# Ring slots by longest-unused order, and the first output pieces queued earlier

## The chip, the cores and the metric

The kernel runs on one core of a Trainium2 chip. The metric is the device time of one execution in microseconds, taken as the median of several runs. TensorE is called PE here, VectorE DVE, ScalarE ACT, GpSimd POOL and SyncE SP; SP issues nearly all loads.

## The reference, cut to what matters

One decoder layer on 256 tokens with a model width of 2048, in float32:

```python
x = x + 0.5 * swiglu_ffn(rmsnorm(x, ffn1_norm), ffn1_w_in, ffn1_w_out)
proj = rmsnorm(x, mix_norm) @ w_in                     # q, k, v of two head groups, forget gates
mixed = concat(dilated_attention(...), forgetting_attention(...))
x = x + mixed @ w_out
x = x + 0.5 * swiglu_ffn(rmsnorm(x, ffn2_norm), ffn2_w_in, ffn2_w_out)

def swiglu_ffn(x, w_in, w_out):
    gate, up = split(x @ w_in, 2)                      # D_FF = 5504 columns each
    return (silu(gate) * up) @ w_out
```

Nearly all of the time goes into products of 256 tokens with weight matrices that are read from HBM once.

## The kernel before

**Weights.** A weight tile arrives from HBM in float32 and is split in two parts of reduced precision: ACT copies it to `whi` (the high part), DVE subtracts to get `wlo` (the low part), and PE adds three products per tile (high x high, high x low, low x high). The unit of this work is a half: 128 x 1024 weights, or 128 x 768 in the narrow last unit. Halves are numbered h = 0 to 859 over the whole kernel, and each engine goes through them in that order. Three counters carry the order: `weights_hi` (ACT's splits), `weights_lo` (DVE's) and `weights_used` (PE has finished the half).

**The ring.** The two parts of a half lie in one of four slots of `whi` and `wlo`. In units 1 to 9 of each FFN there is a fifth slot, `fifth`, which lies over raw slot 1 (lines 247 and 248). `ring_slot(h)` (lines 119 to 125) gives the slot as h mod 4, or in those units as the distance from the start of unit 1, mod 5. `RING_LAST[h]` is the half that had the slot before; ACT may split h only after PE has finished that one (lines 993 and 994). The distance h - RING_LAST[h] is 4 or 5 inside a stage. Where the two rules meet it is not: the first four halves of unit 10 of FFN 1 (h 232 to 235) have distances 1, 6, 6, 6, those of unit 10 of FFN 2 (h 726 to 729) 4, 4, 3, 8, and those of unit 1 of FFN 2 (h 510 to 513) 2, 2, 6, 6.

**FFN input.** The 5504 columns are done in 11 units of 512 (unit 10: 384). Unit 0 is 16 plain halves. A later unit has 24 halves: six k tiles plainly, as GA, GB, GC for the gate and UA, UB, UC for the up part, and ten k tiles in five pairs by a seven-product scheme whose products are named T1, B11, B21, T2, T3, B22, T4 (lines 44 to 47). Its order on PE is T1, the fifth pair of T1 and B11, B11, GA, GB, B21, T2, GC, T3, B22, UA, T4, UB, UC (lines 754 to 775). T1, T2, T3 and T4 are made from sums of loaded pieces: DVE makes T1 and T3 (`sum_t1`, `sum_t3`), and T2 and T4 come, in most units, from a DMA of POOL that adds a piece to the sum (`add_piece`, lines 592 to 597). In DVE's program the sums for the next unit's T1 stand between UB's and UC's splits (lines 1645 to 1650), and the previous unit's SwiGLU products (`swiglu`) between the splits of B11 and GA (line 1609). For T1 of unit 1, ACT also waits until DVE has split all of unit 0 (lines 1146 and 1147), since the fifth slot lies over a raw slot of that unit.

**FFN output.** Two passes, each over 43 k tiles as 22 pieces of 1 MB (pairs of k tiles): plain halves from k 16 on, and four groups of four k tiles in the same scheme. Pass 0 begins with the plain halves k 16 to 21, then T1 and B11 of group 0, then k 22. The first pieces are in order pair 8 (k 16, 17), pair 9 (k 18, 19), pairs 0 and 1 (group 0), pair 10 (k 20, 21), pair 11.

**Loads.** Loaded pieces go to raw slots: 0 to 5, and smaller ones for the plain pieces of units. `raw_slot(n)` names the slot; before a load SP waits until the slot's last piece has been split (`wait_free`, lines 438 to 452), and as SP's queue is in order, everything behind waits too. In unit 10 the pieces UA, UB and UC wait for GA, GB and GC to be split; the output pieces follow behind UC (lines 542 to 547). Pieces 0 and 1 take raw slots 2 and 0 (held until B11 and B21 are split, the latter released with T4's first split), pieces 2 and 3 slots 3 and 4 (B12, B22), piece 4 (pair 10) slot 1. When unit 10 is split, POOL reloads x, 2 MB (`x_again`, line 601).

## Time and profile before

| | |
|---|---|
| median of 3 runs | 1764.94 us (1764.66 to 1767.88) |
| the profiled execution | 1766.37 us, span 1764.6 us |
| busy share of the span | PE 99%, LDWEIGHTS 82%, DVE 83%, ACT 63%, POOL 5% |
| loaded and stored by DMA | 405.03 MB, 230 GB/s over the span |
| granted TensorE clock | 1.00 over the span |

The span runs from the first to the last instruction. A row of a timeline gives the start, the duration, the engine, the line, what is written and read, and in brackets the idle time before it and what ended that. A row with x2 or more stands for several instructions in a row. A matmul's record is longer than the step from one matmul to the next, so successive records overlap.

### The profile page before, as it was taken

To read this page: it belongs to the slowest core of one execution; us is meant where nothing else is said; L and a number is where in the kernel's file an instruction comes from. 1 tells how busy PE (TensorE), PEld (TensorE's weight loads), DVE (VectorE), ACT (ScalarE), POOL (GpSimd) and SP (SyncE) were. 2 spreads that over 40 slices of the span, in tenths; PEclk is the share of its full clock that TensorE was granted. 3 is DMA by queue.
4 is the path that set the end of the run, shared out by engine and by line. 5 is a ranking of instruction groups with operands and counts; after the bars stand their busy time and mean duration, and the time that the engine had idled before them with its cause. 6 is when DMAs were issued, how large, how long until landed. Compare 5 with 4: busy or idle time off the path is not lost.

```text
span 1764.6 us, 21435 instructions
## 1 busy us (share of the span) xinstructions
PE 1747.3 (99%) x7976; PEld 1449.7 (82%) x7976; DVE 1472.9 (83%) x1778; ACT 1103.4 (63%) x1461; POOL 94.9 (5%) x111
## 2 busy tenths in 40 slices
PE   9999999999999999999999999999999999999999
PEld 7888888888878888888888888788888888877887
DVE  7999899997899998575655655889999898899998
ACT  7676667666666666454544554667766676566665
POOL 0000100000000001100000000000000000000000
DMA  9898889986655556555455557699999897764762
GB/s 378 255 295 271 259 263 262 279 265 176 248 215 190 204 214 209 185 185 186 156 184 167 167 170 271 227 268 266 275 278 280 274 277 212 238 205 167 255 217 89
DMA packets 168327, 405.03 MB, mean 230 GB/s; under 512 B 9016, under 2 KB 18000, under 8 KB 162848
## 3 DMA queue, kind: packets, MB, share of 16 engines
q1 hardware_dynamic: 154208, 342.03, 53.7%
q0 software_dynamic: 12896, 59.67, 17.0%
q10 hardware_dynamic: 1120, 1.97, 0.3%
q8 instruction: 64, 1.05, 0.2%
q14 instruction: 39, 0.32, 0.0%
HBM read 351.57 MB, written 5.79 MB: 203 GB/s over the span
## 4 chain that ended last, share of the span: by engine, by line
PE 91%; DVE 4%; DMA 3%; ACT 1%; issue 1%; SPq 0%; ACTq 0%; DVEq 0%
PE bank L692 8%; PE bank L694 8%; PE bank L693 8%; PE bank L719 7%; PE bank L721 7%; PE bank L720 7%; PE bank L653 7%; PE bank L655 7%; PE bank L654 6%; PE bank L799 5%; PE bank L801 5%; PE bank L800 5%; PE bank L825 3%; PE bank L826 3%; PE bank L827 3%; DMA raw<-ffn_w_out 2%
## 5 line engine op out<-in xcount | busy, mean ns | idle before, releaser
L1356 DVE TENSOR_TENSOR wlo<-raw,whi 128x1024 fp32r<-128x1024 f32 (+1 forms) x466 | 559.1, 1207 | 179.1 <-ACT whi L995 173.4
L995 ACT ACTIVATE whi<-raw 128x1024 fp32r<-128x1024 f32 (+1 forms) x466 | 485.7, 1046 | 301.5 <-PE bank L655 184.0
L719 PE MATMUL bank<-whi,xs 128*128 128x512 f32 (+1 forms) x528 | 205.5, 389 | 4.6 <-DVE wlo L1356 3.6
L721 PE MATMUL bank<-whi,xs 128*128 128x512 f32 (+1 forms) x528 | 203.2, 385 | 0.0
L720 PE MATMUL bank<-wlo,xs 128*128 128x512 f32 (+1 forms) x528 | 202.9, 384 | 0.0
L799 PE MATMUL bank<-whi,aw_hi 128*128 128x512 f32 x420 | 165.0, 393 | 3.8 <-DVE wlo L1356 3.8
L801 PE MATMUL bank<-whi,aw_lo 128*128 128x512 f32 x420 | 163.7, 390 | 0.0
L800 PE MATMUL bank<-wlo,aw_hi 128*128 128x512 f32 x420 | 163.5, 389 | 0.0
L653 PE MATMUL bank<-whi,xs 128*128 128x512 f32 x384 | 155.1, 404 | 0.4 <-DVE wlo L1356 0.4
L655 PE MATMUL bank<-whi,xs 128*128 128x512 f32 x384 | 150.1, 391 | 0.0
L654 PE MATMUL bank<-wlo,xs 128*128 128x512 f32 x384 | 149.5, 389 | 0.0
L995 ACT ACTIVATE whi<-tsum 128x1024 fp32r<-128x1024 f32 (+1 forms) x96 | 96.6, 1032 | 55.3 <-DMA tmini<-minis 20.1
L1356 DVE TENSOR_TENSOR wlo<-tsum,whi 128x1024 fp32r<-128x1024 f32 (+1 forms) x96 | 111.1, 1185 | 12.6 <-ACT whi L995 12.5
L1220 ACT ACTIVATE whi<-raw 128x1024 fp32r<-128x1024 f32 x80 | 84.7, 1058 | 58.8 <-PE bank L801 29.4
L719 PEld LDWEIGHTS bank<-whi,xs 128*128 128x128 f32 x528 | 99.1, 188 | 26.4 <-ACT p1s L1163 2.9
L692 PE MATMUL bank<-whi,xs 128*128 128x512 f32 (+1 forms) x312 | 119.4, 383 | 0.0
L693 PE MATMUL bank<-wlo,xs 128*128 128x512 f32 (+1 forms) x312 | 119.3, 382 | 0.0
L694 PE MATMUL bank<-whi,xs 128*128 128x512 f32 (+1 forms) x312 | 119.3, 382 | 0.0
L721 PEld LDWEIGHTS bank<-whi,xs 128*128 128x128 f32 x528 | 99.1, 188 | 19.1
L720 PEld LDWEIGHTS bank<-wlo,xs 128*128 128x128 f32 x528 | 99.2, 188 | 18.0
L692 PE MATMUL bank<-whi,sf 128*128 128x512 f32 (+1 forms) x260 | 99.8, 384 | 3.1 <-DVE wlo L1356 3.1
L693 PE MATMUL bank<-wlo,sf 128*128 128x512 f32 (+1 forms) x260 | 99.4, 382 | 0.0
(257 smaller groups left out, 3541.1 us busy)
## 6 DMA issues: line engine op xcount, KB each, us to landing
raw<-ffn_w_in SPq DMA_DIRECT2D x86, 1024.0 KB, 6.9
raw<-ffn_w_out SPq DMA_DIRECT2D x84, 1024.0 KB, 6.5
raw<-w_in SPq DMA_DIRECT2D x48, 1024.0 KB, 5.0
raw<-ffn_w_in SPq DMA_DIRECT2D x75, 512.0 KB, 7.4
tsum<-raw POOLq DMA_DIRECT2D x35, 1024.0 KB, 7.8
minis<-ffn_w_in SPq DMA_DIRECT2D x72, 256.0 KB, 7.7
last_plain<-ffn_w_in SPq DMA_DIRECT2D x36, 512.0 KB, 9.3
raw<-w_out SPq DMA_DIRECT2D x16, 1024.0 KB, 5.0
```

Source lines behind the costliest of these rows:

```text
L653: mm(banks[b][:, 0:w], stationary[:, k, 0, tok], hi, start=k == 0, stop=False, skip_group_check=True)
L654: mm(banks[b][:, 0:w], stationary[:, k, 0, tok], lo, start=False, stop=False, skip_group_check=True)
L655: last = mm(banks[b][:, 0:w], stationary[:, k, 1, tok], hi, start=False, stop=k == k_total - 1, skip_group_check=True)
L692: mm(bank_out[:, 0:w], st_hi, hi, start=start, stop=False, skip_group_check=True)
L693: mm(bank_out[:, 0:w], st_hi, lo, start=False, stop=False, skip_group_check=True)
L694: return mm(bank_out[:, 0:w], st_lo, hi, start=False, stop=stop, skip_group_check=True)
L719: mm(banks[b][:, 0:w], xs[:, k + i, 0, tok], hi, start=starts[b] and k + i == 0, stop=False, skip_group_check=True)
L720: mm(banks[b][:, 0:w], xs[:, k + i, 0, tok], lo, start=False, stop=False, skip_group_check=True)
L721: last = mm(banks[b][:, 0:w], xs[:, k + i, 1, tok], hi, start=False, stop=k + i == last_k, skip_group_check=True)
L799: mm(bank_out[:], st_hi, hi, start=i == 0, stop=False, skip_group_check=True)
L995: A(hi_of(h)[:, 0:n_el], src, ACT.Copy).then_inc(weights_hi, 1)
L1356: V.tensor_tensor(lo_of(h)[:, 0:n_el], src, hi_of(h)[:, 0:n_el].bitcast(f32), ALU.subtract).then_inc(weights_lo, 1)
```

## The change

The ring slot of each half is now found by a loop over all halves: it takes the slot used longest ago, among four, or among five in units 1 to 9. The fifth slot enters as the last used when these units begin. All distances become 4 or 5. ACT's wait for unit 0 in unit 1 moves from T1 to just ahead of B11's second half, which is the first in the fifth slot.

Output pieces take raw slots in the order 2, 1, 0 rather than 2, 0, 1, and so do the pieces of the mixer and of its output projection; the first pieces of FFN 2 take slots 0, 2, 1, 3, 4, 5, 0, 1. With that piece 1 of each output projection takes raw slot 1 and piece 4 slot 0. SP issues output piece 0 between UA and UB of unit 10 and piece 1 between UB and UC (`out_load`); the rest follow behind UC as before.

```diff
--- before.py
+++ after.py
@@ -116,19 +116,21 @@
     return IN[u] + (2 * IN_HALVES + UNIT_HALVES * (j - 1) if j else 0)
 
 
+def five(h):
+    return any(unit_half(u, 1) <= h < unit_half(u, UNITS - 1) for u in range(2))
+
+
+RING, RING_LAST, _seen = {}, {}, {s: s - SLOTS for s in range(SLOTS)}
+for _h in range(END):
+    if five(_h) and not five(_h - 1):
+        _seen[SLOTS] = _h - 0.5
+    RING[_h] = min(range(SLOTS + five(_h)), key=lambda slot: _seen[slot])
+    RING_LAST[_h] = _seen[RING[_h]] if _seen[RING[_h]] == int(_seen[RING[_h]]) else -1
+    _seen[RING[_h]] = _h
+
+
 def ring_slot(h):
-
-
-    for u in range(2):
-        if unit_half(u, 1) <= h < unit_half(u, UNITS - 1):
-            return (h - unit_half(u, 1)) % (SLOTS + 1)
-    return h % SLOTS
-
-
-RING_LAST, _seen = {}, {}
-for _h in range(END):
-    RING_LAST[_h] = _seen.get(ring_slot(_h), -1)
-    _seen[ring_slot(_h)] = _h
+    return RING[h]
 
 
 IN_P, OUT_P = [0, 0], [0, 0]
@@ -163,10 +165,10 @@
         if OUT_P[u] <= n < end:
             c, i = (n - OUT_P[u]) // ACT_PAIRS, (n - OUT_P[u]) % ACT_PAIRS
             q = OUT_LOADS[c][i] - 2 * OUT_GROUPS[c]
-            return 3 + (2 * c * OUT_GROUPS[0] + OUT_LOADS[c][i]) % 3 if q < 0 else (c * ACT_PLAIN[0] + q + FIRST_OUT_SLOT) % 3
-    for first, slots in ((IN_P[1], RAW_SLOTS), (QKV_P, QKV_RAW_SLOTS), (0, RAW_SLOTS)):
-        if n >= first:
-            return (n - first + (sum(ACT_PLAIN) + FIRST_OUT_SLOT if slots == QKV_RAW_SLOTS else 0)) % slots
+            return 3 + (2 * c * OUT_GROUPS[0] + OUT_LOADS[c][i]) % 3 if q < 0 else (FIRST_OUT_SLOT - c * ACT_PLAIN[0] - q) % 3
+    if n >= IN_P[1]:
+        return (0, 2, 1, 3, 4, 5, 0, 1)[n - IN_P[1]]
+    return (FIRST_OUT_SLOT - sum(ACT_PLAIN) - (n - QKV_P)) % QKV_RAW_SLOTS if n >= QKV_P else n % RAW_SLOTS
 
 
 def transfers(n):
@@ -480,6 +482,13 @@
                 wait_free(n)
                 sp.dma_start(raw[:, slot, 0:tiles * w].rearrange("p (k f) -> p k f", k=tiles), src).then_inc(raw_full[slot], 16)
 
+            def out_load(u, i):
+                c, i_c = divmod(i, ACT_PAIRS)
+                t = 2 * OUT_LOADS[c][i_c]
+                tiles = min(2, FT - t)
+                w_out = io[f"ffn{u + 1}_w_out"][0].rearrange("(t p) d -> p t d", p=P)
+                piece(OUT_P[u] + i, w_out[:, t:t + tiles, 2 * W * c:2 * W * (c + 1)], tiles, 2 * W)
+
             x_rows = io["x"][0].rearrange("(b p) d -> p b d", p=P)
             x_block = io["x_block"]
 
@@ -489,7 +498,6 @@
 
             for u in range(2):
                 w_in = io[f"ffn{u + 1}_w_in"][0].rearrange("(k p) f -> p k f", p=P)
-                w_out = io[f"ffn{u + 1}_w_out"][0].rearrange("(t p) d -> p t d", p=P)
                 for j in range(UNITS):
                     n, w = IN_P[u], UNIT_W[0]
                     gate, up = slice(0, w), slice(D_FF, D_FF + w)
@@ -534,17 +542,16 @@
                             form_piece(u, j + 1, "B11")
                         for name in ("UA", "UB", "UC"):
                             plain_piece(u, j, name)
+                            if j == UNITS - 1 and name != "UC":
+                                out_load(u, "UA UB".split().index(name))
                         if j + 1 < UNITS:
                             for name in ("B12", "B22", "B21"):
                                 form_piece(u, j + 1, name)
                             for name in ("GA", "GB", "GC"):
                                 plain_piece(u, j + 1, name)
-                n = OUT_P[u]
-                for c in range(PASSES):
-                    for q in OUT_LOADS[c]:
-                        t, tiles = 2 * q, min(2, FT - 2 * q)
-                        piece(n, w_out[:, t:t + tiles, 2 * W * c:2 * W * (c + 1)], tiles, 2 * W)
-                        n += 1
+                for i in range(2, PASSES * ACT_PAIRS):
+                    out_load(u, i)
+                n = OUT_P[u] + PASSES * ACT_PAIRS
                 if u == 0:
                     w_mix = io["w_in"][0].rearrange("(k p) f -> p k f", p=P)
                     for g in range(GROUPS):
@@ -645,7 +652,7 @@
 
             def half(h, banks, ks, w, stationary, k_total):
                 pe.wait_ge(weights_lo, h + 1)
-                slot = h % SLOTS
+                slot = ring_slot(h)
                 for i, k in enumerate(ks):
                     hi, lo = whi[:, slot, i * w:(i + 1) * w], wlo[:, slot, i * w:(i + 1) * w]
                     for b in range(TB):
@@ -785,7 +792,7 @@
                     ends = OUT_LEN[1] - 3 if u == 1 and c == 1 else OUT_LEN[c]
                     for i, item in enumerate(OUT_ITEMS[c][:ends]):
                         h = OUT[u] + OUT_AT[c] + i
-                        slot = h % SLOTS
+                        slot = ring_slot(h)
                         if item[0] == "plain":
                             k = item[1]
                             a, a_in = act_slot(c, k)
@@ -846,7 +853,7 @@
                             steps = [(FT - 3, 0, W), (FT - 2, 0, W // 2), (FT - 1, 0, W // 2), (FT - 2, W // 2, W), (FT - 1, W // 2, W)]
                         for k, c0, c1 in steps:
                             h = out_half(1, 1, ("plain", k))
-                            slot, (a, a_in) = h % SLOTS, act_slot(1, k)
+                            slot, (a, a_in) = ring_slot(h), act_slot(1, k)
                             pe.wait_ge(weights_lo, h + 1)
                             st_hi, st_lo = aw_hi[:, a, a_in, tok], aw_lo[:, a, a_in, tok]
                             hi, lo = whi[:, slot, n * W + c0:n * W + c1], wlo[:, slot, n * W + c0:n * W + c1]
@@ -1143,14 +1150,14 @@
                     loaded(unit_piece(u, j, name))
                     split(base + half, plain_half(unit_piece(u, j, name), w2), w2)
 
-                if j == 1:
-                    act_e.wait_ge(weights_lo, base)
                 for i in range(2):
                     act_e.wait_ge(sums_done, 4 * first + 1 + i)
                     split(base + T1 + i, t_half(i, w), w2)
                 loaded(n11)
                 split_two(base + T1_B11, tmini[:, 0:w], form_last(n11, w), w)
                 for i in range(2):
+                    if j == 1 and i:
+                        act_e.wait_ge(weights_lo, base)
                     split(base + B11 + i, form_half(n11, i, w), w2)
                 plain_split("GA", GA)
                 act_e.wait_ge(weights_used, base + T1_B11 + 1)
@@ -1217,7 +1224,7 @@
                                    "B21": quarter(n1, 0), "B22": quarter(n1, 1), "T4": pair(tsum[:, 2 * W:4 * W])}[f]
                             if RING_LAST[h] >= 0:
                                 act_e.wait_ge(weights_used, RING_LAST[h] + 1)
-                            A(pair(whi[:, h % SLOTS, :]), src, ACT.Copy).then_inc(weights_hi, 1)
+                            A(pair(whi[:, ring_slot(h), :]), src, ACT.Copy).then_inc(weights_hi, 1)
                             if f in ("T1", "B11"):
                                 group_act_hi(u, c, g, (0,) if f == "T1" else (1,))
                         if i == T4_ENDS[c] - 1:
@@ -1669,7 +1676,7 @@
                             src = {"T1": pair(tsum[:, 0:2 * W]), "B11": quarter(n0, 0), "T3": quarter(n0, 1), "T2": quarter(n0, 0),
                                    "B21": quarter(n1, 0), "B22": quarter(n1, 1), "T4": pair(tsum[:, 2 * W:4 * W])}[f]
                             dve.wait_ge(weights_hi, h + 1)
-                            V.tensor_tensor(pair(wlo[:, h % SLOTS, :]), src, pair(whi[:, h % SLOTS, :]).bitcast(f32),
+                            V.tensor_tensor(pair(wlo[:, ring_slot(h), :]), src, pair(whi[:, ring_slot(h), :]).bitcast(f32),
                                             ALU.subtract).then_inc(weights_lo, 1)
                         ahead = OUT_ITEMS[c][i + 1:] + (OUT_ITEMS[c + 1] if c + 1 < PASSES else [])
                         for d, item1 in enumerate(ahead[:6]):
```

## Rows read from the trace of the kernel before

**Rows 1.** The page, engine shares: busy us (share of span) x instructions.

```profile
PE 1747.3 (99%) x7976; PEld 1449.7 (82%) x7976; DVE 1472.9 (83%) x1778; ACT 1103.4 (63%) x1461; POOL 94.9 (5%) x111
```

**Rows 2.** Windows: us; busy (xcount) PE, PEld, DVE, ACT, POOL; clock; DMA; GB/s.

```profile
459.00:469.00 10.00, 10.00 (x49) 8.32 (x48) 7.64 (x14) 2.88 (x5) 0.00 (x0) 1.00 1.02 425
...
482.00:672.00 190.00, 190.00 (x831) 155.08 (x830) 182.85 (x212) 127.32 (x169) 0.96 (x1) 1.00 0.53 194
```

**Rows 3.** PE timeline, FFN 1 into unit 10: start, us, ..., [idle before <-releaser].

```profile
419.65 0.39 PE L720 MATMUL bank<-fifth,xs 128*128 128x512 f32 x1
...
423.27 0.39 PE L721 MATMUL bank<-whi,xs 128*128 128x512 f32 x1
...
425.74 0.41 PE L692 MATMUL bank<-whi,sf 128*128 128x384 f32 x1 [2.08 <-DVE wlo L1356]
...
430.87 0.34 PE L694 MATMUL bank<-whi,xs 128*128 128x384 f32 x1
...
432.20 0.41 PE L719 MATMUL bank<-whi,xs 128*128 128x384 f32 x1 [0.99 <-DVE wlo L1356]
```

**Rows 4.** ACT and DVE timelines, same place as Rows 3.

```profile
423.76 1.58 ACT L995 ACTIVATE whi<-tsum 128x768 fp32r<-128x768 f32 x2 [7.78 <-PE bank L721]
...
424.63 1.83 DVE L1356 TENSOR_TENSOR wlo<-tsum,whi 128x768 fp32r<-128x768 f32 x2 [6.28 <-ACT whi L995]
...
429.05 0.75 DVE L1421 SCALAR_TENSOR_TENSOR gset<-bank,rstd,gset 128x512 f32<-128x512 f32 x1
...
431.10 0.95 DVE L1356 TENSOR_TENSOR wlo<-raw,whi 128x768 fp32r<-128x768 f32 x1
```

**Rows 5.** PE timeline, FFN 2, unit 10: its first matmul and GA's first.

```profile
1497.95 0.33 PE L692 MATMUL bank<-whi,sf 128*128 128x384 f32 x1
...
1505.00 0.41 PE L719 MATMUL bank<-whi,xs 128*128 128x384 f32 x1 [1.34 <-DVE wlo L1356]
```

**Rows 6.** PE and DVE timeline, FFN 2, unit 1.

```profile
1125.32 1.22 DVE L1356 TENSOR_TENSOR wlo<-tsum,whi 128x1024 fp32r<-128x1024 f32 x1 [1.10 <-ACT whi L995]
...
1126.69 0.47 PE L692 MATMUL bank<-whi,sf 128*128 128x512 f32 x1
...
1128.02 1.23 DVE L1356 TENSOR_TENSOR wlo<-tsum,whi 128x1024 fp32r<-128x1024 f32 x1 [1.47 <-ACT whi L995]
...
1135.32 0.47 PE L719 MATMUL bank<-whi,xs 128*128 128x512 f32 x1 [0.24 <-DVE wlo L1356]
```

**Rows 7.** PE timelines, k 20 and k 22 of both output projections.

```profile
471.21 0.47 PE L799 MATMUL bank<-whi,aw_hi 128*128 128x512 f32 x1 [0.42 <-DVE wlo L1356]
...
479.90 0.47 PE L799 MATMUL bank<-whi,aw_hi 128*128 128x512 f32 x1 [0.25 <-DVE wlo L1356]
...
1546.41 0.47 PE L799 MATMUL bank<-whi,aw_hi 128*128 128x512 f32 x1 [2.84 <-DVE wlo L1356]
...
1555.10 0.47 PE L799 MATMUL bank<-whi,aw_hi 128*128 128x512 f32 x1 [0.28 <-DVE wlo L1356]
```

**Rows 8.** ACT timelines, k 20 of both output projections.

```profile
468.75 1.06 ACT L995 ACTIVATE whi<-raw 128x1024 fp32r<-128x1024 f32 x1 [4.00 <-DMA raw<-ffn_w_out]
...
1543.95 1.06 ACT L995 ACTIVATE whi<-raw 128x1024 fp32r<-128x1024 f32 x1 [6.42 <-DMA raw<-ffn_w_out]
```

**Rows 9.** SP, POOL and ACT timelines, FFN 1, around unit 10's end.

```profile
432.13 2.10 SPq L475 DMA_DIRECT2D raw<-ffn_w_in  x2
...
442.89 0.46 SPq L481 DMA_DIRECT2D raw<-ffn_w_out  x1
...
450.88 2.17 SPq L481 DMA_DIRECT2D raw<-ffn_w_out  x4
...
427.69 0.86 POOL L596 DMA_DIRECT2D tsum<-raw  x1 [27.35 <-DVE wlo L1362]
...
456.40 0.75 POOL L601 DMA_DIRECT2D x<-x  x1 [26.96 <-DVE wlo L1356]
...
434.64 0.85 ACT L995 ACTIVATE whi<-tsum 128x768 fp32r<-128x768 f32 x1 [2.15 <-DMA tmini<-minis]
```

## The prediction

> **What bounds the kernel now.** I read the page's engine shares first: TensorE (PE) is busy for 1747.3 of the 1764.6 us [rows 1], so at most its pauses and slow restarts can be won while the number of matmuls stays. Next came the table of windows. In the steady stretches PE is busy all the time at full granted clock (the column PEclk reads 1.00), and VectorE (DVE) is close behind it, 182.85 of 190 us in the first output projection [rows 2]. Last I looked for the windows in which PE is not busy, and read PE's timeline there. The idle time lies at the start, in FFN 1's first units, at the mixer's start and at the end, which the change does not touch, and in five places that it does: the last unit of each FFN, unit 1 of FFN 2, and the beginning of each FFN's output projection.
>
> The idle column understates a pause, since a matmul's record is longer than its step. Sixteen steps from 419.65 to 423.27 give 0.226 us each beside records of 0.39; for the 384-column unit, 29 steps from 425.74 to 430.87 give 0.177 (0.173 without the slow first one) [rows 3]. A pause therefore costs its idle figure plus 0.16 us. "Perfetto Trace Analysis" of the Trainium skill, in "Identifying the Most-Contended Engine", goes further: matmul busy time is no measure of TensorE's headroom, LDWEIGHTS busy time is. By that rule the headroom would be 18% (82% in rows 1), by the matmul row 1%. Neither is the prize here; the idle figures alone would make the sum below about 1 us smaller.
>
> **Part 1: ring slots, last units.** A ring slot is refilled by ScalarE (ACT) after PE's last use of it, then DVE writes the low part, then PE may start. With fixed remainders the first half of FFN 1's unit 10 (h 232) falls into slot 0, just used by h 231: distance 1. ACT stands idle for 7.78 us until 423.76 and DVE for 6.28 until 424.63 [rows 4], and PE, done with h 231 at 423.27 + 0.23 = 423.50, starts unit 10 at 425.74 and waits again for the half GA until 432.20 [rows 3]. From the end of h 231 to GA that is 8.70 us for 30 matmuls, which need 30 x 0.173 = 5.20.
>
> After the change h 232, 233 and 234 use the slots of 227, 228 and 229, all free before h 231 ends; their data are there (in program order DVE's sums of T1 stand ahead of its last split of unit 9). The fifth slot is dropped here, so h 235 (B11's first half) has to wait for h 231. Its chain is what T1's was: ACT 0.26 us after the end of 231, DVE at 1.13 (424.63 in rows 4), two splits 1.83, then the swiglu steps queued ahead of GA's split, 431.10 - 429.05 = 2.05, GA's split 0.95 and 0.15 to PE (rows 3 and 4): 1.13 + 1.83 + 2.05 + 0.95 + 0.15 = 6.1 to 6.2. Take 6.16. So a stall of 0.96 us stays at GA, now behind swiglu. Gain in FFN 1: 8.70 - 6.16 = 2.54. In FFN 2 the old remainders gave distances 4, 4, 3 and 8; GA starts 1505.00 - 1497.95 = 7.05 after the unit's first matmul, which follows h 725 without a pause [rows 5]. Gain 7.05 - 6.16 = 0.89. Bounds for both: if GA's split came in time, 5.20 each, 1.92 more together; if the waits at GA stayed as they are (1.15 and 1.50), 0.73 less. The chain is the nearest row, so 6.16.
>
> From GA on DVE works without a pause in that unit, so everything behind keeps its distance to GA, and no other stall appears.
>
> **Part 2: ring slots, unit 1 of FFN 2.** The two T1 halves had distance 2, so each was split only while PE was one half from needing it: DVE idles 1.10 us before the first, at 1125.32, and 1.47 before the second, at 1128.02. GA then starts at 1135.32, 8.63 us after the unit's first matmul at 1126.69, for 30 steps of 0.2266 = 6.80 [rows 6]. With distance 4 the slots are free two halves earlier, DVE goes from its sums into T1 without either pause, and GA is ready 1.10 + 1.47 = 2.57 us earlier, at 1132.7. PE reaches it at 1126.69 + 6.80 = 1133.49. Gain 1.83. Least 0 (something else holds T1), 1.47 with the second pause alone, most 1.83, since the steps themselves remain. I take 1.83. The moved wait (all of unit 0 split before the fifth slot's first use, now ahead of the fifth half only) holds nothing in either place: ACT comes there after unit 0's splits anyway. Cost 0; if it held, it would hold no longer than before.
>
> **Part 3: the first output pieces.** At the fifth half of each projection, k 20, ACT waits for a transfer (pair 10): 4.00 us in FFN 1 and 6.42 in FFN 2, until 468.75 and 1543.95 [rows 8]. Piece 0 is issued at 442.89, right behind UC, though its slot was free when DVE had split B11, at 429.05 (rows 4); the next four go out together from 450.88 to 453.05, pair 10 last, and POOL's 2 MB reload of x joins at 456.40 [rows 9]. The DMA engines are full from 459 to 469 at 425 GB/s [rows 2]. PE's price: in FFN 1 0.42 and 0.25 idle, 0.58 + 0.41 = 0.99 with the 0.16 each; in FFN 2 2.84 and 0.28, 3.00 + 0.44 = 3.44 [rows 7].
>
> After it, piece 0 goes out behind UA (432.13, less 2.5 for part 1) and piece 1 behind UB. Piece 1 takes raw slot 1, which only unit 9's last use held, so neither blocks SP. UB comes one 1 MB load later (2.5 us at 425 GB/s), UC at most two: both are split behind T4, which is later than 450.88 now, so UB (issued by 434.23) has 16 us of cover and UC (just ahead of 442.89) 8. Uncovered it would be 5 us. Of the five pieces two are then gone by about 440. Pieces 2 and 3 need only B12 and B22 and go out ahead of the T4 split that piece 1 used to wait for; pair 10 takes slot 0 and goes out at that split, 450.8, again less the 2.5, with at most one load before it and the reload of x behind it. Two loads at 2.5 us land by about 454, and ACT asks for it at 464.75 - 2.54 = 462.2. The stalls at k 20 go; the one at k 22 hangs on DVE's queue, which k 20 held up, and goes too. Gain 0.99 + 3.44 = 4.43; least 0; without the two at k 22 3.58. What is late next: DVE, which has 4% to spare in the stage [rows 2].
>
> **Part 4: labels elsewhere.** The reversed slot order 2, 1, 0 is the same cycle with other names. At FFN 2's start the three first pieces take the slots in the order in which they fall free, so the first loads go out earlier; PE does not wait there, gain 0. Piece 7 then waits for piece 2's split rather than piece 1's, two halves of 12 steps later (5.4 us); it is needed nine halves (24 us) after that, and the slowest landing here, pair 10's, took at most 17.9. Cost 0, without cover 5.4.
>
> **Sum.** 2.54 + 0.89 + 1.83 + 4.43 = 9.7 us. The profiled execution took 1766.37, of which 1764.6 are the span; it would take 1756.7. The median of the runs is 1764.94, 1.43 below the profiled one, so the median forecast is 1755.2. With the bounds of parts 1 and 3 its own range is 1753.3 (GA's waits gone, 1.92 more) to 1756.8 (GA's waits as they are and those at k 22 kept, 0.73 + 0.85 less).
>
> **Rivals.**
> *Only one half works.* (a) The loads stay late: pair 10 still shares the DMA engines with the reload of x, its landing took 15.7 to 17.9 us before. For it: those engines are full there. Against: 2 MB are gone from the queue. Gain 5.26, 1759.7. (b) The ring gain is eaten because DVE, busy without a pause in the last unit, holds PE later in that unit. Against: DVE has the same work behind GA as before. Gain 4.43 plus at most part 2's 1.83: 1758.7 to 1760.5.
> *No change to speak of.* DVE sets the pace over whole stages and gives all stalls back. For: 96% in rows 2. Against: PE has no idle time in those 190 us. 1764.9.
> *Slower: the early loads collide with the accumulating DMA.* In the last unit POOL adds B22 to T1 by a DMA issued at 427.69, and ACT gets it at 434.64, 6.95 us later [rows 9]. In the new order it goes out when T1 is split, DVE's 6.28 us of idling earlier, at 421.4, and nothing is late if it lands by 434.64 - 2.54 = 432.1: 10.7 us of room, and about as much in FFN 2. If the loads meet it and stretch it beyond that, each further us stops PE, in both FFNs. At 15.6 us the whole gain is gone; at pair 10's 17.9 it costs 2 x 7.2 = 14.4, and the time is 1769.6. Against: it should be over before piece 0 goes out at about 430. "DMA: Bandwidth & Descriptors" of the Trainium skill, in "Issuing engines are not separate DMA queues", has all queues interleave on the same 16 engines. By that rule POOL's queue is no protection; the trace agrees so far, since SP's loads of rows 9 slowed beside POOL's reload. If part 1 failed, so that the DMA went out at 427.69 as now, the two would meet.
>
> **How the numbers follow.** Forecast 0.66; one half only 0.20; no change 0.09; slower 0.05. A change under 0.2%, 3.5 us, can't be told from none here. The first two cases are faster: 0.86, with 0.09 the same and 0.05 slower. The range reaches from 1753.3 to the one-half cases, 1760.5.
>
> **What would show it.** Right: GA of either last unit starts 6.1 to 6.2 us after the last matmul of unit 9 with about 0.8 us idle on DVE; unit 1 of FFN 2 without idle; ACT's transfer waits at k 20 gone; PE's idle total down from 17.3 to about 9.5. Wrong: a DMA wait ahead of T2's split in the last units, a wait at UB or UC, ACT still waiting for pair 10, or new PE idle time behind GA.

## The result, and the profile after

The kernel after takes 1753.65 us (median of 5 runs, 1753.02 to 1754.28); the kernel before, run beside it, 1764.90 us. The ratio is 0.9934, with a 95% interval of 0.9920 to 0.9947: 11.3 us faster, where 9.7 was forecast. The time lies above the lower bound of the likeliest case, 1753.3, but 1.55 us below the forecast.

The profiled execution of after took 1753.02 us, of which 1751.2 are its span, 13.4 us less than before's. That is 2.1 us more than the medians differ, since before's profiled execution was 1.47 above its median and after's 0.63 below. Cut at places that both traces have, the 13.4 us come from here:

| stretch of the span | before | after | gained | forecast |
|---|---|---|---|---|
| start to the first output projection (FFN 1's units) | 459.01 | 456.42 | 2.59 | 2.54 |
| first output projection | 227.54 | 224.83 | 2.71 | 0.99 |
| mixer and FFN 2's units | 845.25 | 842.35 | 2.90 | 0.89 + 1.83 = 2.72 |
| second output projection | 229.60 | 224.47 | 5.13 | 3.44 |

A projection runs here from the start of its first matmul to the start of its last; the other two stretches are what lies ahead of each. The ring's parts are within 0.2 us of the forecast; the output pieces brought 7.84 us instead of 4.43. That is the miss.

The page's engine shares, busy us (share of the span) x instructions, to be held against [rows 1]:

```profile
PE 1742.3 (99%) x7976; PEld 1451.8 (83%) x7976; DVE 1473.4 (84%) x1778; ACT 1106.5 (63%) x1461; POOL 94.9 (5%) x111
```

PE's idle time fell from 17.3 to 1751.2 - 1742.3 = 8.9 us (9.5 was forecast). So 8.4 of the 13.4 us were idle time on PE's rows, and 5.0 us were lost before where PE's rows say busy.

**The ring, last units.** PE's timeline, after, FFN 1 from the last matmul of unit 9 to GA, and FFN 2 from unit 10's first matmul to GA; [rows 3] and [rows 5] answer to them:

```profile
423.21 0.39 PE L728 MATMUL bank<-whi,xs 128*128 128x512 f32 x1
423.44 0.33 PE L699 MATMUL bank<-whi,sf 128*128 128x384 f32 x1
...
428.49 0.34 PE L701 MATMUL bank<-whi,xs 128*128 128x384 f32 x1
429.60 0.41 PE L726 MATMUL bank<-whi,xs 128*128 128x384 f32 x1 [0.77 <-DVE wlo L1363]
...
1490.65 0.33 PE L699 MATMUL bank<-whi,sf 128*128 128x384 f32 x1
...
1496.82 0.41 PE L726 MATMUL bank<-whi,xs 128*128 128x384 f32 x1 [0.78 <-DVE wlo L1363]
```

Unit 10 follows unit 9 in one step, 0.23 us, and GA starts 429.60 - 423.44 = 6.16 us later; in FFN 2 1496.82 - 1490.65 = 6.17. The forecast was 6.16. What is left is the wait at GA, 0.77 and 0.78 us idle.

DVE's timeline, after, at the same place ([rows 4] before):

```profile
424.51 2.02 DVE L1363 TENSOR_TENSOR wlo<-raw,whi 128x768 fp32r<-128x768 f32 x2 [3.54 <-ACT whi L1002]
426.46 0.74 DVE L1428 SCALAR_TENSOR_TENSOR gset<-bank,rstd,gset 128x512 f32<-128x512 f32 x1
...
428.50 0.95 DVE L1363 TENSOR_TENSOR wlo<-raw,whi 128x768 fp32r<-128x768 f32 x1
```

The chain behind the wait is the one that was priced: DVE begins on B11 at 424.51, runs the swiglu steps from 426.46 to 428.50, and then splits GA.

**The ring, unit 1 of FFN 2.** PE's timeline, after ([rows 6] before):

```profile
1121.32 0.39 PE L699 MATMUL bank<-whi,sf 128*128 128x512 f32 x1
...
1128.12 0.39 PE L726 MATMUL bank<-whi,xs 128*128 128x512 f32 x1
```

GA comes 6.80 us after the unit's first matmul, 8.63 before, without a wait: the 1.83 us of the forecast.

**The output pieces.** SP's and POOL's timelines, after ([rows 9] before):

```profile
429.95 0.46 SPq L483 DMA_DIRECT2D raw<-ffn_w_out  x1
...
431.73 0.42 SPq L483 DMA_DIRECT2D raw<-ffn_w_out  x1
...
421.27 0.86 POOL L603 DMA_DIRECT2D tsum<-raw  x1 [20.99 <-DVE wlo L1369]
...
453.81 0.75 POOL L608 DMA_DIRECT2D x<-x  x1 [30.80 <-DVE wlo L1363]
```

Pieces 0 and 1 go out behind UA and UB, and the accumulating DMA at 421.27 (421.4 was forecast). ACT's timeline, after, at k 20 of both projections ([rows 8] before):

```profile
462.06 1.04 ACT L1002 ACTIVATE whi<-raw 128x1024 fp32r<-128x1024 f32 x1
...
1529.23 1.05 ACT L1002 ACTIVATE whi<-raw 128x1024 fp32r<-128x1024 f32 x1
```

The waits for pair 10, 4.00 and 6.42 us, are gone, and with them PE's four waits of [rows 7]: the rows there have no bracket any more. ACT begins k 20 at 462.06 (462.2 was forecast).

**Where the rest came from.** The window of after that answers to the 190 us of [rows 2], begun as long after its projection's start (columns as there):

```profile
479.40:669.40 190.00, 190.00 (x838) 156.80 (x837) 182.84 (x212) 127.80 (x169) 3.37 (x5) 1.00 0.54 195
```

PE is busy for 190.00 of 190 us in both kernels, at a granted clock of 1.00, and DVE for the same time within 0.01 us. But after has 838 matmul rows in the window and before 831: 7 steps of 0.2267, 1.6 us, that PE lost in a stretch in which its rows show no idle time. Here is one of the places, before, as PE's timeline has it:

```profile
503.30 0.39 PE L827 MATMUL bank<-whi,aw_lo 128*128 128x512 f32 x1
503.64 0.47 PE L799 MATMUL bank<-whi,aw_hi 128*128 128x512 f32 x1
503.94 0.39 PE L800 MATMUL bank<-wlo,aw_hi 128*128 128x512 f32 x1
```

The steps are 0.34 and 0.30 us instead of 0.2267. No idle time is shown, because the first record ends at 503.69, behind the next one's start. The loads of PE's weights (PEld) show it, since their records, 0.19 us, are shorter than the step. The load for the matmul at 503.64, and DVE's split of the same weights, before:

```profile
503.61 0.19 PEld L799 LDWEIGHTS bank<-whi,aw_hi 128*128 128x128 f32 x1 [0.35 <-issue]
...
502.27 1.22 DVE L1356 TENSOR_TENSOR wlo<-raw,whi 128x1024 fp32r<-128x1024 f32 x1
```

All waits of PEld, before, from 486 to 552 us (what was waited for: us in total, times, longest):

```profile
PEld bank L799 <- issue: 1.9, 6, 0.3
PEld bank L825 <- DVE wlo L1672: 1.1, 3, 0.4
```

and in after from 483 to 549, the same stretch of the projection to 0.5 us:

```profile
PEld bank L806 <- issue: 0.6, 2, 0.3
PEld bank L832 <- DVE wlo L1679: 0.2, 1, 0.2
```

Nine waits against three, and the three come late, at 531.85, 533.38 and 545.81. Added up over the steps of 512-column matmuls, what each takes beyond 0.2267 (the small excesses: over 0.02 us, up to 0.22) comes to 1.98 us in either projection of before (22 steps each) and to 0.46 and 0.50 in after (6 each).

They come from waits for DVE, although the view names no releaser for six of the nine ("issue"). The split that the matmul at 503.64 needs began at 502.27 and took 1.22 us; PE starts 0.15 us behind its end, as at GA. So it is with the other five (0.14 to 0.15); the three that the view puts down to DVE start 0.05 to 0.06 us behind DVE's split. Of the 22 steps in the first projection of before, 9 are these waits and 11 the slower step right behind a wait; the two others stand in after as well. And DVE is the slower engine in this part. DVE's timeline at the step that writes the low part of a group's activation sums (`sfo`), in three successive groups of the first pass, before:

```profile
492.11 1.22 DVE L1459 TENSOR_TENSOR sfo<-gset,sfo 128x1024 fp32r<-128x1024 f32 x1
...
515.84 1.22 DVE L1459 TENSOR_TENSOR sfo<-gset,sfo 128x1024 fp32r<-128x1024 f32 x1
...
539.58 1.22 DVE L1459 TENSOR_TENSOR sfo<-gset,sfo 128x1024 fp32r<-128x1024 f32 x1
```

and after:

```profile
486.85 1.22 DVE L1466 TENSOR_TENSOR sfo<-gset,sfo 128x1024 fp32r<-128x1024 f32 x1
...
510.58 1.22 DVE L1466 TENSOR_TENSOR sfo<-gset,sfo 128x1024 fp32r<-128x1024 f32 x1
...
534.32 1.22 DVE L1466 TENSOR_TENSOR sfo<-gset,sfo 128x1024 fp32r<-128x1024 f32 x1
```

A group takes DVE 23.73 to 23.74 us in both kernels. PE's first matmul with `sfo` in each group, after:

```profile
485.71 0.39 PE L832 MATMUL bank<-whi,sfo 128*128 128x512 f32 x1
...
508.83 0.39 PE L832 MATMUL bank<-whi,sfo 128*128 128x512 f32 x1
```

and before:

```profile
489.64 0.50 PE L825 MATMUL bank<-whi,sfo 128*128 128x512 f32 x1
...
513.38 0.50 PE L825 MATMUL bank<-whi,sfo 128*128 128x512 f32 x1
```

PE needs 23.12 us for a group where nothing holds it, and takes DVE's 23.74 before. So in the first pass of a projection DVE sets the pace. In after DVE ends its split of k 20 at 465.72 us, some 2.3 us before PE comes to it (by PE's steps from the projection's start); this lead lasts until 531.85, where the first of the three waits comes. In before it had lost its lead at k 20, waiting for pair 10. DVE's timeline, before, k 20 of both projections:

```profile
469.84 1.23 DVE L1356 TENSOR_TENSOR wlo<-raw,whi 128x1024 fp32r<-128x1024 f32 x1 [2.67 <-ACT whi L995]
...
1545.04 1.23 DVE L1356 TENSOR_TENSOR wlo<-raw,whi 128x1024 fp32r<-128x1024 f32 x1 [5.08 <-ACT whi L995]
```

In after DVE has no idle time there. 2.67 and 5.08 us: these, and not PE's idle figures, are what the projections of before are longer by (2.71 and 5.13).

### The profile page after: what moved, and what is told of

It is laid out like the page before. It is cut to its first block, busy times and chain, and to the rows that moved or that the text cites. A ratio compares the mean times of both kernels' runs of the same rounds, so it can differ in the third digit from the quotient of the medians.

```text
span 1751.2 us, 21435 instructions
## 1 busy us (share of the span) xinstructions
PE 1742.3 (99%) x7976; PEld 1451.8 (83%) x7976; DVE 1473.4 (84%) x1778; ACT 1106.5 (63%) x1461; POOL 94.9 (5%) x111
## 3 DMA queue, kind: packets, MB, share of 16 engines
q10 hardware_dynamic: 1120, 1.97, 0.3%
## 4 chain that ended last, share of the span: by engine, by line
PE 95%; DVE 3%; DMA 1%; ACT 0%; issue 0%; SPq 0%; POOL 0%; DVEq 0%; ACTq 0%
PE bank L699 8%; PE bank L700 8%; PE bank L701 8%; PE bank L726 8%; PE bank L728 7%; PE bank L727 7%; PE bank L660 7%; PE bank L662 7%; PE bank L661 7%; PE bank L806 5%; PE bank L808 5%; PE bank L807 5%; PE bank L833 3%; PE bank L834 3%; PE bank L832 3%; DVE wlo L1363 1%
## 5 line engine op out<-in xcount | busy, mean ns | idle before, releaser
L699 PE MATMUL bank<-whi,sf 128*128 128x512 f32 (+1 forms) x260 | 99.6, 383 | 0.0
L701 PE MATMUL bank<-whi,sf 128*128 128x512 f32 (+1 forms) x260 | 99.4, 382 | 0.0
```

Source lines behind the costliest of these rows:

```text
L699: mm(bank_out[:, 0:w], st_hi, hi, start=start, stop=False, skip_group_check=True)
L701: return mm(bank_out[:, 0:w], st_lo, hi, start=False, stop=stop, skip_group_check=True)
```

## The experiments

A run's short name stands in the heading. "Projections" are the lengths of the two output projections, 224.83 and 224.47 us in after. The kernel before, run beside them on three chips, took 1766.03, 1766.11 and 1766.87 us; the ratios are to that.

### e1_ring_only: the ring's edit alone

The kernel before with the loop that picks ring slots and the moved wait in unit 1; output pieces as before. The edit, in part:

```diff
-def ring_slot(h):
-    for u in range(2):
-        if unit_half(u, 1) <= h < unit_half(u, UNITS - 1):
-            return (h - unit_half(u, 1)) % (SLOTS + 1)
-    return h % SLOTS
...
+    RING[_h] = min(range(SLOTS + five(_h)), key=lambda slot: _seen[slot])
```

> The changed ring order and the moved wait alone; output pieces keep their raw slots and stay queued behind UC. Theory (DVE's lead): the ring pays only up to GA of the last units, 2.6 + 0.9, and 1.8 in unit 1 of FFN 2, 5.3 in all: 1759.6 us. The waits at k 20 stay (0.4 and 2.8 us idle or thereabouts), and so do the slow restarts at the later groups of each output projection, since DVE still arrives late. Rival (the ring order itself smooths the output projections): the slow restarts go too, about 8.5 in all, 1756.4 us.

Measured: 1760.80 us, ratio 0.9972 (0.9961 to 0.9984), 5.2 us less. Start to projection 456.86, mixer and FFN 2 842.40: both gains of the ring, whole. Projections 226.36 and 229.45, with small excesses of 1.86 and 1.97 us. PE has no wait at k 20 of FFN 1 in this execution, and yet that projection is 1.53 us longer than after's. DVE's timeline at k 20:

```profile
466.54 1.23 DVE L1358 TENSOR_TENSOR wlo<-raw,whi 128x1024 fp32r<-128x1024 f32 x1 [1.52 <-ACT whi L997]
...
1538.74 1.23 DVE L1358 TENSOR_TENSOR wlo<-raw,whi 128x1024 fp32r<-128x1024 f32 x1 [4.97 <-ACT whi L997]
```

1.52 us idle, and 4.97 in FFN 2, where the projection is 4.98 longer. So the price stands on DVE's row, even where PE's row has none.

### e2_loads_only: the output pieces' edit alone

The changed order of raw slots and the early queueing, with the ring as before. The edit, in part:

```diff
-            return 3 + (2 * c * OUT_GROUPS[0] + OUT_LOADS[c][i]) % 3 if q < 0 else (c * ACT_PLAIN[0] + q + FIRST_OUT_SLOT) % 3
+            return 3 + (2 * c * OUT_GROUPS[0] + OUT_LOADS[c][i]) % 3 if q < 0 else (FIRST_OUT_SLOT - c * ACT_PLAIN[0] - q) % 3
...
+                            if j == UNITS - 1 and name != "UC":
+                                out_load(u, "UA UB".split().index(name))
```

> The new order of loads and raw slots alone; the ring keeps its fixed remainders. Theory (DVE's lead): the waits at k 20 and k 22 go, 4.4 us, and with them the slow restarts of 0.05 to 0.13 us at the later groups, about 1.7 us per FFN, 7.5 to 8 in all: 1757.1 us; GA of unit 10 in FFN 1 still starts 8.7 us after the last matmul of unit 9. Rival (the prediction's figure): 4.4 us only, 1760.5 us, with the slow restarts still there.

Measured: 1759.30 us, ratio 0.9965 (0.9952 to 0.9977), 6.7 us less, between the theory's 7.5 and the rival's 4.4; the interval, 4.1 to 8.5 us, excludes neither. The trace decides: in it the projections are after's, 224.83 and 224.55, with small excesses of 0.49 and 0.54, and the rest is before's. The profiled execution lost 2 us at its start, which the edit does not touch:

```profile
10.96 0.47 PE L724 MATMUL bank<-whi,xs 128*128 128x512 f32 x1 [1.92 <-DVE xs L1576]
```

The other four runs are 1.6 to 2.3 us shorter than this one; what they lost there, no profile shows. The two parts add up: 5.2 + 6.7 = 11.9 us, and after gains 12.0 on a chip of this set (a0_after_again).

### b0_before_again: the kernel before once more

> The kernel before, unchanged, for a second profile. The profiled execution of before took 1766.4, 1.5 above its median; the theory is that the landing of pair 10 differs from execution to execution: this profile then has another wait at k 20 in FFN 2 (2.84 us idle in the first) by about as much as its span differs from 1764.6. Rival: the wait is the same and the difference lies elsewhere.

Measured: 1765.59 us, projections 226.81 and 229.49. DVE idles for 1.96 and 4.98 us at k 20, and PE's wait there in FFN 1, 0.42 us in the first trace, is absent. The projection is 0.73 us shorter than in the first trace, as DVE's idle time is by 0.71. So pair 10's landing in FFN 1 differs by some 0.7 us between these two executions, and the first trace of before was the later one.

### e7_dve_delay: DVE held at k 20

The kernel after; DVE does its split of k 20 in the first pass three times. The edit, in part:

```diff
+                            if c == 0 and k == 20:
+                                dve.wait_ge(weights_hi, h + 1)
+                                for i_again in range(2):
+                                    V.tensor_tensor(lo_of(h)[:, 0:2 * W], piece_half(n, k % 2, 2 * W), hi_of(h)[:, 0:2 * W].bitcast(f32),
+                                                    ALU.subtract).then_inc(again, 1)
+                                    dve.wait_ge(again, 2 * u + i_again + 1)
...
```

> The changed kernel, with DVE's split of k 20 done three times over in each FFN (2.3 us more of DVE's time, same result). Theory: DVE's lead over PE at k 20, about 2.2 us, is used up; a wait of about 0.4 us comes back at k 22 and the slow restarts at the later groups come back with about 1.7 us, 2 to 2.5 us per FFN: 4 to 5 in all, 1757.6 to 1758.6 us. Rival (the restarts hang on the order of loads or slots, not on DVE's lead): at most 0.5 us per FFN, 1753.7 to 1754.6 us.

Measured: 1758.18 us, ratio 0.9956 (0.9944 to 0.9969), some 4 us above after's 0.9932. The two splits more, in DVE's timeline:

```profile
464.63 2.48 DVE L1676 TENSOR_TENSOR wlo<-raw,whi 128x1024 fp32r<-128x1024 f32 x2
```

The distance of the `sfo` steps of groups 0 and 1 grows by 2.44 and 2.42 us, and the projections to 227.28 and 226.98, 2.45 and 2.51 more. On PE's rows 0.18 to 0.27 us at k 20 and k 22 are all that shows; the rest is small excesses, 1.90 and 1.95 us. No load was late here: a late DVE is enough to bring back the small excesses that before showed in its projections.

### e8_delay_pass2 and e9_delay_late: where a hold of DVE costs

The same hold as e7's, at k 32 of the second pass; and one split more instead of two, at k 32 of the first pass. Both edits are shown against e7's, in part.

```diff
-                            if c == 0 and k == 20:
+                            if c == 1 and k == 32:
...
```

> The kernel after, with DVE's split of k 32 in the second pass of each output projection done three times, so that DVE is held 2.3 to 2.5 us there, as at k 20 of the first pass in e7_dve_delay. Theory (DVE sets the pace in the first pass alone: its group cycle is 23.73 us there against PE's 23.12, and so what DVE loses at k 20 is paid in full; in the second pass PE sets the pace, and DVE idles 1.44 us per group): nothing is lost beyond 0.2 us per projection, the projections stay at 224.8 to 225.0 and 224.5 to 224.7 us, and the time is that of the kernel after, 0.993 of before. Rival (any hold of DVE of this length stops PE and is followed by a run of slow restarts, wherever it stands): 2.4 us per projection as at k 20, 4.5 to 5 us in all, 0.9957 of before.

Measured: 1754.59 us, ratio 0.9930 (0.9918 to 0.9943). Projections 225.19 and 225.28: 0.36 and 0.81 us more, for a hold of 2.5. The theory's 0.2 was too little, the rival's 2.4 far too much. The lead that DVE has there is not quite as long as the hold, and PE's row shows what is left in FFN 2:

```profile
1705.41 0.47 PE L807 MATMUL bank<-whi,aw_hi 128*128 128x512 f32 x1 [0.52 <-DVE wlo L1364]
```

```diff
-                            if c == 0 and k == 20:
+                            if c == 0 and k == 32:
...
-                                for i_again in range(2):
+                                for i_again in range(1):
...
```

> The kernel after, with DVE's split of k 32 in the first pass of each output projection done twice: DVE is held 1.14 to 1.25 us, half as long as in e7_dve_delay and two groups later. Theory (DVE sets the pace over the whole first pass, and whatever it loses before the pass ends is paid in full): 1.1 to 1.3 us per projection, 226.0 and 225.6 us, 2.2 to 2.6 us in all, without any idle figure of over 0.1 us on PE's rows. Rival (it is the place k 20, where DVE has just entered with no lead, that makes the loss; two groups later DVE is ahead by more than a split's time): under 0.3 us per projection and 0.6 in all.

Measured: 1755.86 us, ratio 0.9937 (0.9924 to 0.9951). DVE's timeline has the split more at 520.91, and its next one 1.25 us later:

```profile
520.91 1.22 DVE L1676 TENSOR_TENSOR wlo<-raw,whi 128x1024 fp32r<-128x1024 f32 x1
522.16 1.23 DVE L1364 TENSOR_TENSOR wlo<-raw,whi 128x1024 fp32r<-128x1024 f32 x1
```

Projections 226.09 and 225.78, 1.26 and 1.31 us more. The hold is paid in full, two groups behind k 20 and at half the size. That no idle figure would be seen was wrong: PE's row at 523.53 has 0.77 us. So at both places tried in the first pass a hold of DVE costs its length, and at the one in the second pass a seventh to a third of it.

### e5_reload_later: the kernel before, with the reload of x moved

Rings and output pieces as before; POOL's 2 MB reload of x waits for the split of k 21.

```diff
             def x_again(u):
-                pool.wait_ge(weights_lo, OUT[u])
+                pool.wait_ge(weights_lo, out_half(u, 0, ("plain", 21)) + 1)
```

> The kernel before with one edit: POOL's reload of x waits for the split of k 21's half and not for the FFN's last input half, so that it goes out behind pair 10's landing. Rings and output pieces are as before. Theory (pair 10's late landing alone makes both the stalls at k 20 and k 22 and the slow restarts behind them; it is late because the 2 MB reload shares the engines with it): pair 10 lands some 4 us or more earlier, about 460 us in FFN 1, the waits at k 20 and k 22 go and the small restarts fall from 1.98 to 0.5 us per projection: output projections of 224.8 and 224.5 us, gain 2 + 5 = 7 us, about 0.9960 of the kernel before. Rival (the reload is not what makes it late, but the four loads issued together at 450.88 us are): waits and restarts as before, gain under 1 us. A third: the reload, later by some 15 us, is late for the first use of x, and a wait on x_back stands at the projection's end.

Measured: 1758.70 us, ratio 0.9959 (0.9947 to 0.9972), 7.4 us less with that one line. Projections 224.80 and 224.65, with small excesses of 0.49 and 0.65; PE has no wait at k 20 or k 22. ACT's wait for pair 10 is gone in FFN 1; in FFN 2 1.53 of the 6.42 us are left, and 0.20 of them reach DVE. POOL's timeline in FFN 1 and DVE's at k 20 of FFN 2:

```profile
470.87 0.75 POOL L601 DMA_DIRECT2D x<-x  x1 [41.75 <-DVE wlo L1356]
...
1537.38 1.23 DVE L1356 TENSOR_TENSOR wlo<-raw,whi 128x1024 fp32r<-128x1024 f32 x1 [0.20 <-ACT whi L995]
```

The reload goes out at 470.87 instead of 456.40 ([rows 9]), behind pair 10's landing, and no wait for it appears. So with the loads queued as before, pair 10 was late because the reload shared the DMA engines with it. The Trainium skill, "DMA: Bandwidth & Descriptors", section "Issuing engines are not separate DMA queues", says that transfers of all issuing engines interleave on the same 16; the trace agrees: one transfer of POOL's, out of the way of SP's, shortened the kernel by 7.4 us.

### e3_queue_late: the order of slots without the early queueing

The kernel after, with pieces 0 and 1 queued behind UC again. The edit, in part:

```diff
-                            if j == UNITS - 1 and name != "UC":
-                                out_load(u, "UA UB".split().index(name))
...
-                for i in range(2, PASSES * ACT_PAIRS):
+                for i in range(PASSES * ACT_PAIRS):
```

> The kernel after, but pieces 0 and 1 are queued behind UC again; the reversed slots 2, 1, 0 stay. Which half of the output pieces' edit brings pair 10 early, and with it removes the stalls and the slow restarts? Theory (the slots do): with the slots reversed pieces 2 and 3 no longer stand behind the T4 split, and pair 10 takes slot 0, freed early; queued behind UC, all of them still go out at 441 to 448 us, one load is ahead of the others by less, but pair 10 is there by about 462 and the two projections stay at 224.8 and 224.5 us as in the kernel after. Time as the kernel after, within 1 us (its span 1751 to 1752). Rival (the queue place does): with pieces 0 and 1 at 440 all five again share the DMA engines with POOL's reload, pair 10 lands after 465 us, and waits of 0.2 to 2 us at k 20 and some 1.9 us of slow restarts per projection come back: 3 to 5 us longer than the kernel after.

Measured: 1753.54 us, ratio 0.9930 (0.9916 to 0.9943), after's time (1754.16 on the same chip). Projections 224.81 and 224.47. SP's timeline shows all output pieces behind the last input piece, from 440.26 on; pair 10 is the one at 448.25, and POOL's reload stands where after has it:

```profile
439.84 0.37 SPq L477 DMA_DIRECT2D last_plain<-ffn_w_in  x1
440.26 28.42 SPq L483 DMA_DIRECT2D raw<-ffn_w_out  x8
...
448.25 0.37 SPq L483 DMA_DIRECT2D raw<-ffn_w_out  x1
...
453.77 0.75 POOL L606 DMA_DIRECT2D x<-x  x1 [30.81 <-DVE wlo L1361]
```

The two loads put among the last unit's are worth nothing. The slots 2, 1, 0 bring pair 10 in time by themselves: pieces 2 and 3 no longer stand in SP's queue behind piece 1's wait for T4's split. Before, four pieces went out together from 450.88 on, pair 10 as the last at 452.39, 4.0 us ahead of the reload; here they go out one by one, and pair 10 is 5.5 us ahead of it. Since the reload is not moved here, pair 10's lateness in before took both: the four pieces let go together and the reload behind them. Taking away either one (this run, e5_reload_later) removes nearly all of it.

### e6_swiglu_late and a0_after_again: the wait at GA that is left

The kernel after with the swiglu steps behind GA's split in each last unit, and the kernel after unchanged beside it on the same chip.

```diff
-                swiglu(u, j - 1)
+                if j < UNITS - 1:
+                    swiglu(u, j - 1)
                 plain_split("GA", GA)
+                if j == UNITS - 1:
+                    swiglu(u, j - 1)
```

> The kernel after with one edit: in the last unit of each FFN DVE's swiglu steps stand behind GA's split and no longer ahead of it. Theory (the 0.77 us idle at GA that is left in the kernel after is the 2.05 us of swiglu queued ahead of GA's split): GA's split comes 2.05 us earlier, PE's wait at GA goes in both FFNs, 0.77 + 0.16 = 0.93 us each, and the time is 1.9 us below the kernel after, as long as the swiglu's later end holds nothing. Rival (GA's lateness is only moved: DVE has no spare time in that unit, so the same stall stands at GB or UA, behind the swiglu): 0 to 0.5 us gained, with a new wait at GB or UA in PE's rows.

> The kernel after, unchanged, on the same chip as the three others, so that they can be compared with it directly. Both theories: 0.993 of the kernel before, with output projections of 224.5 to 224.8 us, no wait at k 20 and no run of slow restarts, and the two waits at GA of 0.77 us.

Measured: 1751.55 us (1751.15 to 1752.03), ratio 0.9918 (0.9904 to 0.9932); after on the same chip 1754.16 (1753.32 to 1754.47), 0.9932 (0.9919 to 0.9944). The spans differ by 1.8 us, as the theory had it, the medians by 2.6. PE's timeline in FFN 1, the edited kernel, from unit 10's first matmul:

```profile
423.70 0.33 PE L699 MATMUL bank<-whi,sf 128*128 128x384 f32 x1
...
428.75 0.33 PE L701 MATMUL bank<-whi,xs 128*128 128x384 f32 x1
428.92 0.33 PE L726 MATMUL bank<-whi,xs 128*128 128x384 f32 x1
```

GA follows in one step, 5.22 us after the unit's first matmul instead of 6.16, and no new wait stands behind it. This version is faster than both kernels, and none of its four runs reaches the five of after; the 0.94 us per FFN were an order of DVE's work, not a shortage of it.

## Why the prediction was off

**Part 1 and 2, the ring: right, and for the reasons given.** GA 6.16 and 6.17 us after unit 9 (6.16 forecast), 0.77 us idle left (0.8 forecast), unit 1 of FFN 2 without a wait. e1_ring_only has 5.2 us of the 5.26. e6_swiglu_late shows that the rest at GA is the swiglu ahead of it, as the chain was put together. That DVE works without a pause behind GA was not so (four waits for ACT, 2.4 us in all, in either kernel), but PE waits for none of them.

**Part 3, the output pieces: the mechanism right, the size wrong.** That pair 10 comes early and the stalls at k 20 and k 22 go was right; that it shared the DMA engines with POOL's reload is borne out by e5_reload_later, and e3_queue_late shows that the order of slots is enough to bring it early. The step that failed is the term "Gain 0.99 + 3.44 = 4.43": it measured 2.71 + 5.13 = 7.84. It was read from PE's idle column with 0.16 us for each restart. The price was DVE's idle time at k 20:

| FFN 1 / FFN 2 | DVE held (us) | projection longer than after's (us) |
|---|---|---|
| before | 2.67 / 5.08 | 2.71 / 5.13 |
| before again | 1.96 / 4.98 | 1.98 / 5.02 |
| ring only | 1.52 / 4.97 | 1.53 / 4.98 |
| two splits more at k 20 | 2.44 / 2.42 | 2.45 / 2.51 |
| reload later | 0 / 0.20 | -0.03 / 0.18 |
| one split more at k 32 | 1.25 / 1.25 | 1.26 / 1.31 |
| two splits more at k 32 of pass 2 | 2.5 / 2.5 | 0.36 / 0.81 |

In the first pass the hold comes back as it is, to 0.1 us, whatever made it and whatever PE's row shows. The sentences behind the failed term were that "in the steady stretches PE is busy all the time", and, against the rival that DVE sets the pace, "PE has no idle time in those 190 us". The window's 190.00 was true of the records and not of the matmuls. The count of 831 in the same row had it: 190 us hold 838 steps of 0.2267. And "DVE, which has 4% to spare" was a mean over two passes. By the traces DVE is busy for 65.90 of the 66 us from 486 to 552, and has its spare time behind that, in the second pass, where it waits four times for ACT (5.2 us in all). So the rival had the pacemaker right. It had the sign wrong: DVE did not give the stalls back, since a load had made DVE itself late.

The two loads queued early, on which part 3 spent its cover, were neither gain nor risk (e3_queue_late).

**The sum.** With 2.67 + 5.08 = 7.75 in the place of 4.43 the sum would have been 13.0 us, against 13.35 between the two profiled executions. The medians differ by less, 11.3 to 12.0. The first trace of before had pair 10 later than b0_before_again, by whose projections part 3 is worth 1.98 + 5.02 = 7.0 and the whole 12.5 us; another 0.63 is the distance of after's profiled execution from its median. What is left, some 0.6 us, is about the spread of the runs. That the time still lies within the likeliest case, 1753.3 to 1756.8, is luck: its lower end was put there for the waits at GA, 1.92 us, and those did not go.

**The rivals.** "Only one half works" is excluded by e1 and e2, both of which have their part whole. The accumulating DMA and the early loads did not meet to any harm: ACT takes the sum at 432.04, held by PE's use of the slot and not by the DMA. ACT's timeline, after:

```profile
432.04 0.85 ACT L1002 ACTIVATE whi<-tsum 128x768 fp32r<-128x768 f32 x1 [1.95 <-PE bank L728]
```

## What to carry to other kernels

When a late load holds a chain of engines, ask which engine in the chain has the longest cycle in the stretch that follows, and read the price from that engine's idle time. The matmul engine's own stall is what is left after the lead is eaten, and the rest comes back later in pieces that its rows do not show. To see them, count the matmuls in a window or read the waits of the weight loads. Take an engine's spare time from the stretch in question, not from a mean over a whole stage.

## What the runs showed of the hardware

- A 512-column matmul's record is 0.39 us, its step 0.2267, and a wait of up to 0.16 us leaves no idle time on PE's rows. The weight load's record is 0.19 us and shows it: nine waits of 0.30 to 0.39 us in 66 us of before, three of 0.16 to 0.32 in the same stretch of after. "Perfetto Trace Analysis" of the Trainium skill, in "Identifying the Most-Contended Engine", prefers the weight loads' busy share to matmul busy time. Here that share in the 190 us windows went from 155.08 to 156.80 us while PE's stayed at 190.00, so the trace agrees that it sees what the other hides, and the prediction had set the rule aside. As a measure of headroom it misleads here: after's window, at 82.5%, holds all the 838 steps of 0.2267 that fit. The waits ahead of the loads tell more than the share does.
- Moving one 2 MB transfer out of the way of five loads of 1 MB shortened the kernel by 7.4 us (e5_reload_later), while two of those loads could go out some 10 us earlier or not, without any effect (after against e3_queue_late).
- In two executions of the same kernel one transfer of 1 MB held ACT for 4.00 and 3.29 us, so it came some 0.7 us earlier in one than in the other; in FFN 2 the two differ by 0.1 us (6.42 and 6.31).
